# Strassen's seven products for the second pair of tiles in five of eleven feed-forward input iterations

### What is the reference?

```python
def conv_ffn(x, w_up, b_up, w_dw, b_dw, w_down, b_down):
    h = x @ w_up + b_up
    h = causal_depthwise_conv(h, w_dw, b_dw)      # 3 taps along the tokens
    g, val = jnp.split(h, 2, axis=-1)
    return (jax.nn.silu(g) * val) @ w_down + b_down

for i in range(DEPTH):                            # DEPTH = 2
    ...                                           # y = mixer of layer i
    x = layer_norm(DEEPNORM_ALPHA * x + y, norm1_g[i], norm1_b[i])
    y = conv_ffn(x, ...)
    x = layer_norm(DEEPNORM_ALPHA * x + y, norm2_g[i], norm2_b[i])
```

### What does the change do?

In iterations 2 to 6 of 11, in both layers, the second pair's two tiles are computed as a 2 x 2 block product (two halves of the 1024 input channels by gate and value on one side, two halves of the tokens on the other) with seven products of 4 blocks x 3 matmuls on 256 columns. VectorE makes the four weight sums of each such iteration in place in the loaded units, and ten token sums once per layer, eight in iteration 0 and two in iteration 1. ScalarE and VectorE split these sums into high and low parts. Four partial results are copied by ScalarE from PSUM into the padded buffers while the bank goes on accumulating, and VectorE adds four blocks with the bias. In all iterations ScalarE now also writes the newest tap's product, so that VectorE adds two taps instead of three. In iterations 0 to 6 those tap sums are in PSUM. The hidden sums and splits of rows 2 to 6 are made in one go after iteration 7, and the residual is scaled after iteration 8. Some buffers move. The core of the diff, in the order ScalarE, VectorE, TensorE:

```diff
...
+            def started(i, q, v, accs):
+                buf, signal = pads[v]
+                bank = ps[:, bank0 + 2 * q + v, :]
+                eng.wait_ge(w_used, i * 4 + (u0 + 2 * q + v + 1))
+                eng.wait_ge(tap, i * 4 * LATER + (first_tap + 2 * LATER * q - LATER + LATER * v))
+                eng.activation(buf[:, FPAD:], bank, ACT.Identity, bias=par[:, bass.ds(column(i, q, v) + C_FUP_B, 1)])
+                if v == 0:
+                    products_read(i, q)
+                eng.activation(accs[v], bank, ACT.Identity, scale=par[:, bass.ds(newest_at(i, q, v), 1)],
+                               bias=tapb[:, bass.ds(column(i, q, v), 1)]).then_inc(signal, 1)
+            def gate(i, q, accs):
+                eng.wait_ge(tap, i * 4 * LATER + (first_tap + 2 * LATER * q + LATER))
+                eng.activation(gacc[:, :], accs[0], ACT.Silu).then_inc(gs, 1)
...
+            def kept(i, v, t, bank):
+                buf = pads[v][0]
+                eng.wait_ge(tap, i * 4 * LATER + (first_tap + LATER * (v + 1)))
+                eng.activation(buf[:, FPAD + t * HQ:FPAD + (t + 1) * HQ], bank, ACT.Copy).then_inc(snap, 1)
+            def second(i):
+                eng.wait_ge(raw_in[raw3], i * 16 + loads_of(raw3) + 16 * ((u0 + 3) // RAW))
+                eng.activation(v2h, raw[:, raw3, HALF:UNIT], ACT.Copy).then_inc(w_hi, 1)
...
+            def strassen(i, more, between=None):
+                eng.wait_ge(w_used, i * 4 + u0)
+                eng.wait_ge(s_sum, i * 4 + (4 * m0 + 2))
+                eng.activation(wh[:, three, :], raw[:, raw3, :], ACT.Copy).then_inc(s_hi, 1)
+                eng.wait_ge(s_sum, i * 4 + (4 * m0 + 3))
+                eng.activation(sum2h[:, :], raw[:, raw2, 0:HALF], ACT.Copy).then_inc(s_hi, 1)
+                eng.wait_ge(s_sum, i * 4 + (4 * m0 + 4))
+                eng.activation(sum4h, raw[:, raw2, HALF:UNIT], ACT.Copy).then_inc(s_hi, 1)
+                if between:
+                    between()
+                started(i, 0, 0, in_banks)
+                ahead(i, 1)
+                started(i, 0, 1, in_banks)
+                eng.wait_ge(st_pe, i * 5 + (5 * m0 + 1))
+                kept(i, 0, 0, x_bank)
+                gate(i, 0, in_banks)
+                ahead(i, 2)
+                eng.wait_ge(st_pe, i * 5 + (5 * m0 + 2))
+                kept(i, 1, 1, y_bank)
+                eng.wait_ge(st_pe, i * 5 + (5 * m0 + 3))
+                kept(i, 0, 1, x_bank)
+                ahead(i, 3)
+                eng.wait_ge(st_pe, i * 5 + (5 * m0 + 4))
+                kept(i, 1, 0, z_second)
+                if more:
+                    second(i + 1)
+                products_read(i, 1)
+                for v, (buf, signal) in enumerate(pads):
+                    eng.wait_ge(st_rd, i * 4 + (4 * m0 + 2 * v + 2))
+                    eng.activation(in_banks[v], buf[:, FPAD:], ACT.Identity, scale=par[:, bass.ds(newest_at(i, 1, v), 1)],
+                                   bias=par[:, bass.ds(column(i, 1, v) + C_FDW_B, 1)]).then_inc(signal, 1)
+                gate(i, 1, in_banks)
...
+            regular(0, lambda c: his([u0 + c + LEAD] if c else []), in_banks)
+            regular(S_FROM - 1, first_strassen, in_banks)
+            strassen(S_FROM, True, lambda: token_parts((3, 2)))
+            with eng.Fori(S_FROM + 1, S_TO - 1) as i:
+                strassen(i, True)
+            strassen(S_TO - 1, False)
+            eng.wait_ge(pr, 2 * S_TO + layer * KH)
+            for h, f in ((a11h, a11), (a12h, a12)):
+                eng.activation(h[:, late_rows, :], f[:, late_rows, :], ACT.Copy).then_inc(h_hi, NS)
+            with eng.Fori(S_TO, KQ) as i:
+                regular(i, lambda c: ahead(i, c), in_sbuf)
...
+            def taps(i, q, v, accs):
+                buf, signal = pads[v]
+                eng.wait_ge(signal, i * 2 + (q + layer * KH + 1))
+                for k in range(1, FTAPS):
...
+                    eng.scalar_tensor_tensor(out=accs[v], in0=buf[:, off:off + SEQ], scalar=par[:, bass.ds(cw, 1)],
+                                             in1=accs[v], op0=ALU.mult, op1=ALU.add).then_inc(tap, 1)
...
+            def regular(i, split, accs, missing=0):
...
+            def block(i, v, t, bank):
+                part = pads[v][0][:, FPAD + t * HQ:FPAD + (t + 1) * HQ]
+                c = (i * 2 + 1) * 2 + (C_FUP_B + 2 * KH * layer + v)
+                eng.scalar_tensor_tensor(out=part, in0=bank, scalar=par[:, bass.ds(c, 1)], in1=part,
+                                         op0=ALU.add, op1=ALU.add).then_inc(st_rd, 1)
...
+            def second(i):
+                eng.wait_ge(w_hi, i * 4 + (u0 + 4))
+                eng.tensor_tensor(v2l, raw[:, raw3, HALF:UNIT], v2h.bitcast(f32), ALU.subtract).then_inc(w_lo, 1)
...
+            def first_sums(i):
+                eng.wait_ge(w_lo, i * 4 + (u0 + 4 - len(BY_DMA)))
+                eng.tensor_tensor(q22, q21, q22, ALU.add).then_inc(s_sum, 1)
+                eng.tensor_tensor(q21, q11, q21, ALU.subtract).then_inc(s_sum, 1)
+            def second_sums(i):
+                eng.wait_ge(s_sum, i * 4 + (4 * m0 + 2))
+                eng.tensor_tensor(q11, q22, q11, ALU.subtract).then_inc(s_sum, 1)
+                eng.wait_ge(s_sum, i * 4 + (4 * m0 + 3))
+                eng.tensor_tensor(q12, q12, q11, ALU.subtract).then_inc(s_sum, 1)
+            b11, b21, b12, b22 = [[quarter_of(x, k, t).bitcast(f32) for x in (xh, xl)] for k, t in ((0, 0), (1, 0), (0, 1), (1, 1))]
+            token_sums = ((t_f[0], b12[0], b11[0], ALU.subtract, 0), (t_part[0], b12[1], b11[1], ALU.subtract, 0),
+                          (t_f[0], t_f[0], t_part[0], ALU.add, 2),
+                          (t_f[1], b22[0], t_f[0], ALU.subtract, 3), (t_f[1], t_f[1], b22[1], ALU.add, 4),
+                          (t_f[3], b21[0], t_f[1], ALU.subtract, 5), (t_f[3], t_f[3], b21[1], ALU.add, 6),
+                          (t_f[2], b22[0], b12[0], ALU.subtract, 0), (t_part[2], b22[1], b12[1], ALU.subtract, 0),
+                          (t_f[2], t_f[2], t_part[2], ALU.add, 9))
+            def token_sum(first, last):
+                for out, a, b, op, needs in token_sums[first:last]:
+                    if needs:
+                        eng.wait_ge(t_sum, T_SUMS * layer + needs)
+                    eng.tensor_tensor(out, a, b, op).then_inc(t_sum, 1)
+            def token_parts(ns):
+                for n in ns:
+                    j = (0, 1, 3, 2)[n]
+                    eng.wait_ge(t_hi, 4 * layer + n + 1)
+                    eng.tensor_tensor(t_l[j], t_f[j], t_h[j].bitcast(f32), ALU.subtract).then_inc(t_lo, 1)
...
+            def strassen(i, more, between=None):
+                for n, (l, f, h) in enumerate(((wl[:, three, :], b, wh[:, three, :]), (sum2l[:, :], q11, sum2h[:, :]), (sum4l, q12, sum4h))):
+                    eng.wait_ge(s_hi, i * 3 + (3 * m0 + n + 1))
+                    eng.tensor_tensor(l, f, h.bitcast(f32), ALU.subtract).then_inc(s_lo, 1)
+                if between:
+                    between()
+                taps(i, 0, 0, in_banks)
+                ahead(i, 1)
+                taps(i, 0, 1, in_banks)
+                product(i, 0, in_banks)
+                ahead(i, 2)
+                eng.wait_ge(w_used, i * 4 + (u0 + 3))
+                eng.wait_ge(snap, i * 4 + (4 * m0 + 1))
+                block(i, 0, 0, z_first)
+                ahead(i, 3)
+                if more:
+                    second(i + 1)
+                eng.wait_ge(st_pe, i * 5 + (5 * m0 + 5))
+                eng.wait_ge(snap, i * 4 + (4 * m0 + 3))
+                block(i, 0, 1, y_bank)
+                if more:
+                    first_sums(i + 1)
+                eng.wait_ge(w_used, i * 4 + (u0 + 4))
+                eng.wait_ge(snap, i * 4 + (4 * m0 + 4))
+                block(i, 1, 1, x_bank)
+                block(i, 1, 0, x_bank)
+                if more:
+                    second_sums(i + 1)
+                taps(i, 1, 0, in_banks)
+                taps(i, 1, 1, in_banks)
+                product(i, 1, in_banks)
...
+            def first_strassen(c):
+                ahead(S_FROM - 1, c)
+                if c == 0:
+                    token_sum(8, 10)
+                if c == 3:
+                    second(S_FROM)
+                    first_sums(S_FROM)
+                    second_sums(S_FROM)
+                    token_parts((0, 1))
+            def first_tiles(c):
+                if c:
+                    los([u0 + c + LEAD])
+                token_sum(2 * c, 2 * c + 2)
+            eng.wait_ge(x_lo, XN[2 * layer])
+            regular(0, first_tiles, in_banks)
+            regular(S_FROM - 1, first_strassen, in_banks)
+            strassen(S_FROM, True, lambda: token_parts((2, 3)))
+            with eng.Fori(S_FROM + 1, S_TO - 1) as i:
+                strassen(i, True)
+            strassen(S_TO - 1, False)
+            with eng.Fori(S_TO, S_TO + 1) as i:
```

(165 more changed lines are left out.)

133 lines of the change are left out of this document (92 added, 41 removed).

### What does the profiler show before the change?

The page is one execution under the profiler, slowest core; times in us unless marked ns, Lnnn a source line. Parts: engine busy times, 40 slices in busy tenths (PEclk is TensorE's granted clock), DMA queues, the critical chain, the costliest instruction groups (busy, mean ns, idle before and its releaser), DMA issues.

```text
span 1027.8 us, 14241 instructions
## 1 busy us (share of the span) xinstructions
PE 1016.9 (99%) x4731; PEld 842.4 (82%) x4731; DVE 806.6 (78%) x1156; ACT 504.1 (49%) x739; POOL 224.6 (22%) x279
## 2 busy tenths in 40 slices
PE   9999999999999999999999999999999999999997
PEld 7777787988888888888888888898888888888885
DVE  6999978687767767787895869768777776778888
ACT  6889864333334334465454443344343343346553
POOL 1998730413440000000010200052334000000001
PEclk9999999999999999999999999999999999999999
DMA  9756269899995232376655333879999523228652
GB/s 335 217 159 164 62 151 347 177 265 290 228 259 143 102 102 82 118 271 204 195 175 201 118 111 112 308 154 284 270 235 248 148 82 105 99 88 264 201 197 111
DMA packets 64428, 189.71 MB, mean 185 GB/s; under 512 B 7424, under 2 KB 8448, under 8 KB 63872
## 3 DMA queue, kind: packets, MB, share of 16 engines
q1 hardware_dynamic: 44144, 137.76, 39.4%
q0 software_dynamic: 18224, 44.05, 21.7%
q10 hardware_dynamic: 2016, 7.34, 2.0%
HBM read 178.11 MB, written 54.53 MB: 226 GB/s over the span
## 4 chain that ended last, share of the span: by engine, by line
PE 84%; DVE 3%; issue 1%; DMA 1%; ACT 1%; POOL 0%; DVEq 0%; POOLq 0%; ACTq 0%
PE ps L1671 17%; PE ps L1669 17%; PE ps L1670 17%; PE ps L1908 6%; PE ps L1907 6%; PE ps L1906 6%; PE ps L1679 4%; PE ps L1681 4%; PE ps L1680 4%; PE ps L1836 1%; DMA raw<-d_weights 1%; DVE ps L1173 1%; PE ps L1951 1%; PE ps L1953 1%; PE ps L1952 1%
## 5 line engine op out<-in xcount | busy, mean ns | idle before, releaser
L1669 PE MATMUL ps<-xh,wh 128*128 128x512 f32 x816 | 320.3, 392 | 0.4 <-DVE wl L1077 0.3
L1671 PE MATMUL ps<-xh,wl 128*128 128x512 f32 x816 | 317.6, 389 | 0.0
L1670 PE MATMUL ps<-xl,wh 128*128 128x512 f32 x816 | 317.5, 389 | 0.0
L1669 PEld LDWEIGHTS ps<-xh,wh 128*128 128x128 f32 x816 | 153.2, 188 | 33.6 <-issue 1.2
L1670 PEld LDWEIGHTS ps<-xl,wh 128*128 128x128 f32 x816 | 153.2, 188 | 32.8 <-issue 1.2
L1671 PEld LDWEIGHTS ps<-xh,wl 128*128 128x128 f32 x816 | 153.2, 188 | 32.1
L687 ACT ACTIVATE wh<-raw 128x1024 fp32r<-128x1024 f32 x114 | 119.9, 1056 | 81.4 <-PE ps L1908 63.3
L1077 DVE TENSOR_TENSOR wl<-raw,wh 128x1024 fp32r<-128x1024 f32 x101 | 122.6, 1220 | 41.7 <-ACT wh L687 39.9
L536 POOL TENSOR_SCALAR veps<-sqs 128x1 f32<-128x1 f32 x15 | 4.8, 323 | 561.5 <-ACT squares L881 561.5
L1402 DVE TENSOR_TENSOR wl<-raw,wh 128x1024 fp32r<-128x1024 f32 x80 | 97.6, 1220 | 7.6 <-ACT wh L935 7.6
L1906 PE MATMUL ps<-wh,parts 128*128 128x512 f32 x264 | 102.7, 389 | 0.0
(11 more groups left out here) (199 smaller groups left out, 1657.7 us busy)
## 6 DMA issues: line engine op xcount, KB each, us to landing
raw<-d_weights SPq DMA_DIRECT2D x156, 512.0 KB, 4.0
raw<-summed SPq DMA_DIRECT2D x56, 512.0 KB, 4.1
summed<-d_weights POOLq DMA_DIRECT2D x88, 256.0 KB, 8.1
summed<-d_weights SPq DMA_DIRECT2D x66, 256.0 KB, 7.5
summed<-summed POOLq DMA_DIRECT2D x46, 256.0 KB, 5.0
wl<-raw POOLq DMA_DIRECT2D x4, 1024.0 KB, 7.2
wl<-raw POOLq DMA_DIRECT2D x5, 512.0 KB, 7.3
xraw<-d_x_fm SPq DMA_DIRECT2D x8, 256.0 KB, 6.1
```

What stands on the lines that cost most here:

```text
L1669: eng.matmul(ps[:, bank, cols], a, xh[:, k, cols], start=(k == 0), stop=False)
L1670: eng.matmul(ps[:, bank, cols], a, xl[:, k, cols], start=False, stop=False)
L1671: mm = eng.matmul(ps[:, bank, cols], b, xh[:, k, cols], start=False, stop=(k == KD - 1))
```

### How long did it take before?

| | |
|---|---|
| time, median of 3 runs | 1029.84 us (1029.26 to 1030.33) |
| the profiled execution's span | 1027.8 us |
| granted TensorE clock, mean | 0.998 |
| TensorE (PE) busy | 1016.9 us, 99% |
| TensorE weight loads (PEld) busy | 842.4 us, 82% |
| VectorE (DVE) busy | 806.6 us, 78% |
| ScalarE (ACT) busy | 504.1 us, 49% |
| GpSimd (POOL) busy | 224.6 us, 22% |
| first layer's feed-forward input starts | at 183.8 us of the span |

### What was expected?

TensorE, busy 99% of the span, was taken to bound the kernel. 1029.8 - 8.0 saved + 6 of stall gave about 1027.8 us; leaning slightly lower, it predicted 1027.0 us, range 1021.5 to 1033.5.

### What happened to the run time?

New time over old: 1.006, so slower.

The changed kernel takes 1035.76 us (median of four runs, 1034.60 to 1037.64) against 1029.84 us before (four runs too). The ratio is 1.006 with a 95% interval of 1.0048 to 1.0072: slower by 5.9 us, outside the predicted range. The profiled execution spans 1034.2 us, 6.4 us more than the one before.

What follows compares the result with a forecast made beforehand.

Steps and rivals of the forecast that it cites:

- Narrow matmuls start every 0.120 us and wide ones every 0.227, so ten iterations save 8.0 us.: TensorE in Strassen iterations: 84 narrow matmuls take 10.08 us against 10.88 for 48 wide, 0.80 us saved per iteration.
- No stall in the middle iterations, as VectorE has about 2 us to spare.: Middle Strassen iterations: VectorE needs about 19 us against 21 of TensorE, so no stall is expected.
- At the start VectorE is late by about 3 us a layer.: First taps of iteration 2: bank copied away by 247.4 us, wanted at 244.4; stall about 3 us a layer, 6 in all.
- The place and the bank: Iteration 2: TensorE waits for the bank whose partial product ScalarE copies away after VectorE's first taps.
- The delay is VectorE's own new work, the ten token sums (11.5 us) above all.: Start of the loop: VectorE gains token sums 11.5 us, token splits 4.6, first weight sums and splits about 5.5.
- The price of a stall was taken as its length.: Stalls at the start, about 3 us a layer, entered the sum as 6 us, with no other term for them.
- The residual behind the loop costs nothing.: Behind the loop: the residual, 4.6 us at the start before, falls where VectorE has slack.
- a way to a slower kernel: Start of each layer: VectorE's lag nearer 7 us, 14 us against 8 saved, about 1035.5 us; slower was given 0.26.

### Why was the prediction wrong?

The main cause: the first Strassen iteration of each layer starts a chain of splits, sums, taps and a bank copy that takes 16.2 us and cannot begin until its last weight unit is loaded and VectorE is free for it. Both came too late, so TensorE stood for 6.1 us in the first layer and 4.0 us in the second, and its granted clock fell to 0.5 around these waits, which cost 2.8 and 1.6 us more. Together this is about 14.5 us against 8.1 saved, 6.4 us by the profiled executions and 5.9 us by the timed runs. With Strassen begun one iteration later, the kernel took 1022.55 us against 1029.95, and TensorE waited nowhere in the loops.

- *Narrow matmuls start every 0.120 us and wide ones every 0.227, so ten iterations save 8.0 us.* Right: the changed iterations took 20.95 us each in the middle of the loop, against 21.76, so ten save 8.1.
- *No stall in the middle iterations, as VectorE has about 2 us to spare.* Right for the changed kernel: no wait of TensorE between 252 and 420 us. In such an iteration VectorE was busy 17.6 of the 20.95 us. That margin does not cover late loads, though: with the weight copies moved onto these iterations TensorE waited in them, and the kernel took 1047.29 us.
- *At the start VectorE is late by about 3 us a layer.* This is the step that failed. The place and the bank were named rightly, and the size was not: 6.1 and 4.0 us. The prediction counted VectorE's own work forward and had it finish the first taps at 246.9 us; they ended near 249.7. Of the difference 2.0 us are idle time of VectorE in layer 0, behind a load that ScalarE waited 3.07 us for, issued at 219.71 us and in use only from 233.50. The count had looked at how long VectorE works and not at when its input lands. In the second layer VectorE did not wait for this load, and the stall was still about 1 us longer than forecast; what that 1 us is made of was not taken apart.
- *The delay is VectorE's own new work, the ten token sums (11.5 us) above all.* Only half of it: with them left out the kernel still took 1035.19 us, because VectorE then waited 4.07 us for the same load. With only the weight copies moved away a wait of 3.8 us stayed in both layers, and only the shorter one before it, 2.0 us in the first layer, was gone; with both done, the wait at the first Strassen iteration was zero in both layers.
- *The price of a stall was taken as its length.* This is the second failed step, a term that was missing: 4.4 us in both layers together. After the wait the matmuls started 0.213 us apart instead of 0.120, for 6 us in the first layer and 3.5 us in the second. Filling the wait with spare matmuls, which made nothing arrive earlier, kept the clock at 1.00 and gave 1032.26 us, 3.5 us less than the changed kernel. The Trainium skill, "TensorE: Matmul & The Clock Gate", section "What's actually happening", describes a gate that passes half of the clock pulses when the engine has not been busy recently; the granted 0.50 and the distances of 0.213 against 0.120 us agree, and so does the filled run.
- *The residual behind the loop costs nothing.* Nothing in the trace speaks against it; it was not tried alone.

So the prediction's sum, 8.0 us saved less 6 us of stall, was off by 8.4 us: 4.1 are the undersized stall (10.1 us) and 4.4 the missing clock, less the 0.1 that more was saved.

The prediction also named a way to a slower kernel, a lag of VectorE of nearly 7 us a layer through sums, splits and bank copies that wait for each other, and gave 1035.5 us for it (its terms add up to 1035.8). The chain is the one that the trace shows, but the nearness of the time is partly luck: it had 14 us of pure waiting where there were 10.1 of waiting and 4.4 of clock.

The late load, too, has its number. Between 195 and 230 us the unit loads took a median of 11.2 us from issue to landing in the changed kernel, with the copies and accumulating transfers in the same stretch, and 3.2 us with these moved away. These are the load's lines (count, size, then median us to landing) in the changed kernel and with its copies later:

```profile
raw<-d_weights SPq DMA_DIRECT2D x6, 512.0 KB, 11.2
...
raw<-d_weights SPq DMA_DIRECT2D x6, 512.0 KB, 3.2
```

Slow landings are nothing that the change brought: in the kernel before, the same loads took a median of 13.8 us, and TensorE waited for nothing in this loop. The change put a chain of 16.2 us behind one of them. The Trainium skill, "DMA: Bandwidth & Descriptors", section "Queues, rings and completion order", says that each DMA engine takes turns between the queues that have work and works through one queue's descriptors in order; the longer landing agrees with that, though no run here separates waiting behind copies in the same queue from sharing with GpSimd's.

Still open is how much each of the copies and the accumulating transfers adds, and whether the chain could be cut without moving Strassen, for instance by splitting the token operands before the load is there. That was not tried.

### What carries over to other kernels?

When a changed loop needs new operands, write out the chain for its first pass from the landing of the last input to the instruction that needs the result, across engines, and compare its length with the time that is there. Here VectorE was busy for nearly the whole chain, but a count of its work did not tell when the chain could begin. Leaving out one of two parallel delays can show almost nothing (1035.19 us against 1035.76 without the token sums), so test them together as well before acquitting either. And give a stall of several microseconds on TensorE a surcharge for the slow matmuls behind it: here 2.8 us with 6.1 of waiting and 1.6 with 4.0.

### What did the runs show of the hardware?

Narrow products paid even though each matmul brings its own weight load: a 256-column matmul cost 0.120 us and a 512-column one 0.227, so halving the columns costs about 0.007 us extra per narrow matmul, and 84 narrow ones beat 48 wide ones by 0.80 us.

The granted clock did not fall at the end of the longest wait. In layer 0 of the changed kernel TensorE waited 2.01 us, then ran 12 matmuls 0.12 us apart, and the last of them, at 246.28 us, already lasted 0.41 us instead of 0.28; the clock stood at 0.50 to the end of the 3.67 us wait that came after. In layer 1 there was one wait of 3.80 us; the matmul at its end ran at full clock, and the slow ones began 0.55 us later, at 744.63. The clock was back at 1.00 about 6 us after TensorE resumed in layer 0 and about 4 us after in layer 1. Spare matmuls in the waits kept it at 1.00 in both.

Moving transfers is not free when the place they move to is full as well. With the weight copies moved three iterations later the share of the DMA engines fell from 1.03 to 0.25 between 183 and 230 us, but between 250 and 300 us, where it was 0.97 already, it rose to 1.03 and the median landing of a unit from 7.4 to 11.9 us, and the kernel with them took 1047.29 us instead of 1035.76.
